# Choosing experts and reading their tables in one stage, heads in two groups

### What does this kernel compute?

```python
def block(hx):
    q = (hx @ w_q).reshape(TOKEN_BLOCK, PEER_HEADS, 2, HALF_KEY)
    s = jnp.einsum('thpd,phkd->thpk', q, sub_keys)
    s1, i1 = lax.top_k(s[:, :, 0], PEER_TOPK)
    s2, i2 = lax.top_k(s[:, :, 1], PEER_TOPK)
    cand = (s1[..., :, None] + s2[..., None, :]).reshape(TOKEN_BLOCK, PEER_HEADS, PEER_TOPK * PEER_TOPK)
    ids = (i1[..., :, None] * N_KEYS + i2[..., None, :]).reshape(TOKEN_BLOCK, PEER_HEADS, PEER_TOPK * PEER_TOPK)
    top_s, pos = lax.top_k(cand, PEER_TOPK)
    eid = jnp.take_along_axis(ids, pos, axis=-1)
    g = jax.nn.softmax(top_s.astype(jnp.float32), axis=-1).astype(hx.dtype)
    act = jax.nn.gelu(jnp.einsum('td,thkd->thk', hx, u_tab[eid]))
    return jnp.einsum('thk,thkd->td', g * act, v_tab[eid])
```

### Which lines change?

Both phases become one, select_experts, and the 8 heads are taken in two groups of four (G = 2, HG = 4). A step of the loop is now a pair of tokens (r and r + 40) with the 64 picks each of one group: steps 0 to 39 take the picks of heads 0 to 3, steps 40 to 79 those of heads 4 to 7. There are still 80 steps of 128 gathered rows of u and 128 of v. pick_one has two columns of the identity, each broadcast over 64 columns; weigh writes two columns of act_out, 40 apart; the weights have two columns a step, of which the half of the partitions that isn't the token's is zero.

All 16 scores are kept (`scores` has 2 * H places) and TensorE no longer waits for VectorE's ranking; its score matmul has one PSUM buffer in place of two. h2 is transposed after round 3. The exponentials of heads 0 to 3 stand on ScalarE behind rounds 5, 8, 11 and 13, the turning of the first group's picks on TensorE behind the product of round 14. VectorE ranks heads 0 to 3 ahead of the loop. Heads 4 to 7 are cut in five parts each, and one part is done at the end of each of the steps 0 to 19 on VectorE; their exponentials are on ScalarE behind the gelu of the step. At step 19 the ids of the second group are made; TensorE turns them inside spread_h(20). GpSimd waits for ids_ready at steps 0 and 40.

The core of the diff:

```diff
-            phase(top_experts, nc, io, ws, h2, picks)
-            phase(experts_own, nc, io, h2, picks, x1[:], gate2)
+            phase(select_experts, nc, io, ws, h2, picks, x1[:], gate2)
...
+GROUPS_OF_HEADS, TURN_AT, EXP_AT = 2, 14, {5: 0, 8: 1, 11: 2, 13: 3}
...
+        PARTS = 5
+        part_at = lambda t: (HG + t // PARTS, t % PARTS) if t < (H - HG) * PARTS else None
+        ids_at = lambda t: (t + 1) // (HG * PARTS) if t < (H - HG) * PARTS and (t + 1) % (HG * PARTS) == 0 else None
...
+            sync.dma_start(keys[:], io["sub_keys"]).then_inc(const_loaded, 16)
+            sync.dma_start(iota[:], io["iota"][0:NO, 0:TOPK]).then_inc(const_loaded, 16)
+            sync.dma_start(ident[:], io["ident"]).then_inc(ident_loaded, 16)
+            ws.load(sync)
...
-            pool.wait_ge(ids_ready, 1)
-            for t in range(NO):
+            for t in range(STEPS):
                 s = t % SLOTS
+                if t % NR == 0:
+                    pool.wait_ge(ids_ready, t // NR + 1)
...
+            def turn_picks(g):
+
+                pe.wait_ge(normed, (g + 1) * HG)
+                flat = picks[:, 2, g * HG:(g + 1) * HG, :].rearrange("p h k -> p (h k)")
+                for j in range(G):
+                    rows = slice(j * NPK, (j + 1) * NPK)
+                    of_token = ident[0:NO, j * NR:(j + 1) * NR]
+                    pe.matmul(ids_ps(g)[rows, :], ids_f[:, g, :], of_token, start=True, stop=True)
+                    last = pe.matmul(weights_ps(g)[rows, :], flat, of_token, start=True, stop=True)
+                last.then_inc(turned, 1)
...
+                if r == 3:
+                    pe.wait_ge(ident_loaded, 16)
+                    for k in range(KT):
+                        last = pe.transpose(o_ps[:, k // 4, (k % 4) * P:(k % 4 + 1) * P], h2[:, k, :], ident[:])
+                    last.then_inc(h_turned, 1)
+                if r == TURN_AT:
+                    turn_picks(0)
+            scores_of(2 * H - 1)
+            pe.wait_ge(s_copied, 2 * H)
+            pe.wait_ge(ids_ready, 1)
+            pe.wait_ge(weights_ready, 1)
...
+                    if half and t and ids_at(t - 1):
+                        g = ids_at(t - 1)
+                        turn_picks(g)
+                        pe.wait_ge(ids_ready, g + 1)
+                        pe.wait_ge(weights_ready, g + 1)
...
+            def exp_of(i):
+                act.wait_ge(shifted, i + 1)
+                if i >= 2:
+                    act.wait_ge(normed, i - 1)
+                act.activation(soft[:, i % 2], shift[:], ACT.Exp).then_inc(exp_done, 1)
...
+                if part_at(t) and part_at(t)[1] == 3:
+                    exp_of(part_at(t)[0])
+                if ids_at(t):
+                    take_weights(ids_at(t))
...
+            def part_of(i, part):
+                if part < 2:
+                    rank_keys(i, part)
+                elif part == 2:
+                    rank_pairs(i)
+                elif part == 3:
+                    places_of(i)
+                else:
+                    settle(i)
...
+            for i in range(HG):
+                for part in range(PARTS):
+                    part_of(i, part)
+            take_ids(0)
...
+                if part_at(t):
+                    part_of(*part_at(t))
+                if ids_at(t):
+                    take_ids(ids_at(t))
```

More of the change, by code:

```diff
@@ L1897, in top_experts @@
         tok = lambda n, *shape, dt=F32: ctx.enter_context(nc.sbuf_tensor("t_" + n, [NO, *shape], dt))
[L1898 to L1964, removed]
@@ L2056, in experts_own @@
-def experts_own(nc, io, h2, picks, x1, gate2):
-    SLOTS = 4
-    HALF_D = D // 2
-    with ExitStack() as ctx:
         sb = lambda s, *shape, dt=F32: ctx.enter_context(nc.sbuf_tensor("e_" + s, [P, *shape], dt))
         sem = lambda s: nc.alloc_semaphore("e_" + s)
-        ident = sb("ident", P)
-        ids_f = ctx.enter_context(nc.sbuf_tensor("e_ids_f", [NO, P], F32))
-        ids, weights = sb("ids", NO, dt=U32), sb("weights", NO)
+        ws.stage(2 * H)
+        keys, q, ident = sb("keys", 2 * H, N_KEYS), sb("q", 2, NO), sb("ident", P)
@@ L2113, in _, with scores_of @@
         def _(pe):
[L2114 to L2123 removed]
+            pe.wait_ge(const_loaded, 32)
+            pe.wait_ge(widened, 1)
+            def scores_of(r):
+                pe.wait_ge(q_copied, r + 1)
+                if r >= 1:
+                    pe.wait_ge(s_copied, r)
+                pe.matmul(s_ps, q[:, r % 2, :], keys[:, r, :], start=True, stop=True).then_inc(scored_keys, 1)
+            def turn_picks(g):
[7 more added lines that the diff above has]
+                last.then_inc(turned, 1)
+            for r in range(2 * H):
+                if r >= 2:
+                    pe.wait_ge(q_copied, r - 1)
+                ws.product(pe, r, q_ps(r), h2, WIDE).then_inc(ws.used, 1)
+                if r >= 1:
+                    scores_of(r - 1)
+                if r == 3:
[9 more added lines that the diff above has]
+            pe.wait_ge(weights_ready, 1)
             def spread_h(t):
@@ L2184, in _, with wait_apart @@
         def _(dve):
-            flat = lambda n: picks[:, n].rearrange("p h k -> p (h k)")
-            dve.tensor_scalar(ids_f[:], flat(0), float(N_KEYS), None, ALU.mult).then_inc(ids_done, 1)
-            dve.wait_ge(ids_done, 1)
-            dve.tensor_tensor(ids_f[:], ids_f[:], flat(1), ALU.add).then_inc(ids_done, 1)
-            dve.wait_ge(turned, 1)
-            dve.tensor_copy(ids[:], o_ps[:, 0, 0:NO]).then_inc(ids_ready, 1)
+            done = [0]
+            used = [0]
+            def wait_apart(semaphore, value):
+                dve.wait_ge(semaphore, value)
+                dve.tensor_copy(carrier[:, used[0] % TOPK:used[0] % TOPK + 1], iota[:, 0:1])
+                used[0] += 1
@@ new lines, in rank_keys, with rank_pairs @@
+            def rank_keys(i, half):
+                wait_apart(s_copied, 2 * i + half + 1)
+                rank(val[:, half], idx[:, half], scores[:, 2 * i + half], rest)
+            grid = (NO, TOPK, TOPK)
+            pairs = lambda t: t[:].rearrange("p (x y) -> p x y", x=TOPK)
+            def rank_pairs(i):
+                dve.wait_ge(step, done[0])
+                finish(dve.tensor_tensor(pairs(cand), val[:, 0, :, None].to_broadcast(grid),
+                                         val[:, 1, None, :].to_broadcast(grid), ALU.add))
+                wait_apart(step, done[0])
+                rank(top, pos, cand[:], cand_rest)
```

252 lines of the change are left out of this document (131 added, 121 removed).

### Where does the old version spend its time?

One profiled execution on the slowest core, in us unless ns is written; L12 is line 12 of the kernel. 1 busy time (PEld: TensorE's weight loads), 2 busy tenths in 40 slices (PEclk: granted clock), 3 DMA queues, 4 the chain that ended last, 5 costly groups with the idle time before them and its releaser, 6 DMA issues. The chain is left out here.

```text
span 2749.8 us, 61224 instructions; the slowest of 8 cores (2725.2 to 2749.8 us)
## 1 busy us (share of the span) xinstructions
PE 2376.3 (86%) x27526; PEld 1993.6 (73%) x27526; DVE 1344.6 (49%) x2409; ACT 621.1 (23%) x1068; POOL 431.6 (16%) x404
## 2 busy tenths in 40 slices
PE   4675989999986999999999967999697769999997
PEld 2555989999974888888888867999597734444443
DVE  4764777777433545555654632100111954444443
ACT  2231211222234444444444410000100100000001
POOL 0101000000002332342232310000000023333331
PEclk9887999999997999999999978999898979999998
DMA  8747777667541001001100016688585479999995
GB/s 273 254 139 243 256 249 259 236 242 259 164 159 41 29 21 48 31 20 48 48 28 22 8 31 217 215 292 292 172 290 191 157 233 341 339 339 339 339 340 185
DMA packets 105892, 507.94 MB, mean 185 GB/s; under 512 B 19376, under 2 KB 32272, under 8 KB 57760
## 3 DMA queue, kind: packets, MB, share of 16 engines
q1 hardware_dynamic: 73408, 311.92, 33.2%
q0 software_dynamic: 24640, 173.62, 18.5%
q10 hardware_dynamic: 7584, 18.48, 1.8%
HBM read 482.49 MB, written 21.50 MB: 183 GB/s over the span
## 5 line engine op out<-in xcount | busy, mean ns | idle before, releaser
L130 PE MATMUL kvr_ps<-h_hi,kvr_w_hi 128*128 128x320 f32 (+1 forms) x1280 | 310.9, 308 | 60.0 <-DVE kvr_w_lo L119 59.3
L2217 DVE CUSTOM_DVE_ANT_0 e_prod<-e_u,e_h_ps 128x1024 f32<-128x1024 f32 x160 | 195.4, 1221 | 278.8 <-DMA e_u<-in_u_tab,e_ids 264.4
L130 PE MATMUL kvr_ps<-h_lo,kvr_w_hi 128*128 128x320 f32 (+1 forms) x1280 | 307.8, 306 | 0.0
L130 PE MATMUL kvr_ps<-h_hi,kvr_w_lo 128*128 128x320 f32 (+1 forms) x1280 | 307.6, 305 | 0.0
L142 DVE CUSTOM_DVE_ANT_0 kvr_prod<-kvr_ada,cond_rows 128x2048 f32<-128x2048 f32 x128 | 292.8, 2288 | 2.2
L2148 PE MATMUL e_o_ps<-e_v,e_act 128*80 128x512 f32 x640 | 287.5, 592 | 0.5 <-DVE e_act L2208 0.5
L130 PEld LDWEIGHTS kvr_ps<-h_hi,kvr_w_hi 128*128 128x128 f32 x1280 | 224.1, 192 | 66.7 <-DVE kvr_w_lo L119 36.1
L130 PEld LDWEIGHTS kvr_ps<-h_hi,kvr_w_lo 128*128 128x128 f32 x1280 | 224.6, 192 | 0.0
L130 PEld LDWEIGHTS kvr_ps<-h_lo,kvr_w_hi 128*128 128x128 f32 x1280 | 224.5, 192 | 0.0
L1317 POOL TENSOR_TENSOR r_m_l<-r_m,r_masks 128x768 f32<-128x768 f32 x80 | 156.2, 1955 | 430.0 <-PE r_bank L916 202.3
L119 DVE TENSOR_TENSOR kvr_w_lo<-kvr_w_raw,kvr_w_hi 128x1024 fp32r<-128x1024 f32 x96 | 117.4, 1223 | 205.2 <-ACT kvr_w_hi L115 205.2
(11 more groups left out here) (354 smaller groups left out, 4000.5 us busy)
## 6 DMA issues: line engine op xcount, KB each, us to landing
own_w<-in_w_own SPq DMA_DIRECT2D x114, 1024.0 KB, 5.5
kvr_ada<-in_w_ada_rows SPq DMA_DIRECT2D x64, 1024.0 KB, 6.4
kvr_w_raw<-in_w_kvr SPq DMA_DIRECT2D x96, 512.0 KB, 7.0
fr_rows<-in_w_ada_rows SPq DMA_DIRECT2D x20, 1024.0 KB, 8.4
s_kv<-kvr_out ACTq DMA_DIRECT2D x32, 416.0 KB, 2.5
fr_ada<-in_w_ada_early SPq DMA_DIRECT2D x12, 1024.0 KB, 11.8
r_kv<-s_kv SPq DMA_DIRECT2D x28, 416.0 KB, 4.0
x_in<-in_x SPq DMA_DIRECT2D x16, 320.0 KB, 12.2
```

What stands on the lines that cost most here:

```text
L130: last = pe.matmul(out[:, bank, 0:t1 - t0], w, x[:, slot * UK + k, t0:t1], start=(slot == 0 and k == 0 and n == 0), stop=(slot == 1 and k ...
L2217: dve.tensor_tensor_reduce(prod[:], u[:, t % SLOTS, half * HALF_D:(half + 1) * HALF_D], h_ps[:, half, :], 1.0, 0.0, ALU.mult, ALU.add, sco ...
```

### How fast was the old version?

| | us |
|---|---|
| median of three timed runs | 2764.59 |
| lowest, highest | 2755.83, 2768.18 |
| the profiled execution, time | 2751.52 |
| its span on the slowest core (core 6) | 2749.8 |
| spans of the other cores | 2725.2 to 2748.0 |
| top_experts, in this trace | about 2112 to 2213 |
| experts_own | about 2213 to 2730 |

### What was predicted before the run?

The loop was taken as bound by its gathers, the stage ahead by VectorE. Terms: -33.9 + 0.5 = -33.4 us from about 2761, giving 2728 us; 8-in-10 range 2716 to 2745.

### Did it help?

Run time went down by 1.1%.

| | before | after |
|---|---|---|
| median of all four runs, us | 2763.71 | 2731.47 |
| median of the undisturbed ones (four, three), us | 2763.71 | 2730.39 |
| lowest and highest of these, us | 2755.83 to 2768.18 | 2729.38 to 2732.54 |
| the profiled execution, time and span, us | 2751.52, 2749.8 | 2732.54, 2730.8 |

The ratio is 0.9885, with a 95% interval of 0.986 to 0.9909: 32 us less (25 to 39), against 33.4 us forecast, and 2731 us against 2728. A second comparison on another chip gives 0.9881 (0.9852 to 0.9909), medians of 2726.2 against 2756.6 us. Some executions were slowed on whole dies by a lower granted clock; the ratios, the medians from here on and the readings are of the others.

What follows compares the result with a forecast made beforehand.

Steps and rivals of the forecast that it cites:

- The bound: Loop over tokens: bound by its gathers, DMA share 0.97, 6.18 us a step; the stage ahead bound by VectorE.
- Rival 5: Loop: gather rate falls by 7% with two tokens from half the heads each, so the time stays 2761 us; 3%.
- The first gather: End of the selection stage: first gather at about 2183.9 in place of 2217.8, a gain of 33.9 us.
- Rival 1: Selection stage: exponentials miss their places, group 0 complete only near 2195, gain 22 us, 2739 us; 7%.
- What is late next: Loop start: first scoring product at 2192.5, 33.7 us earlier than before; even 5 us later hidden by eight gathers in flight.
- Parts in the loop: First 20 steps: VectorE's parts of heads 4 to 7 hide behind the gathers, cost 0; without that cover 42 us.
- step 20, 0.5 us: Loop step 20: TensorE waits for head 7 and turns the second group, 0 to 3.4 us late, taken as 0.5.
- Rival 3: First 20 steps: VectorE's parts not hidden, 42 us and 10 us of table loads paid, 2780 us, slower; 3%.
- The backlog: Loop: the DMA engines have some 12 us of gathers queued, so an issue delayed by less costs nothing.
- Rival 2: First 20 steps: GpSimd's gather issues held up by VectorE, 6.8 us a step, 12 us given back, 2740 us; 5%.
- Rival 4: Loop: TensorE becomes the bound; at granted clock 0.85 the loop takes 44 us more, 2772 us; 4%.
- The marks: Profile signs: first gather 66 us after first product, scoring products spanning 489 to 491 us; wrong if gather starts after 2190.

Runs made afterwards that it cites:

- exp_early: Changed kernel with exponentials of heads 0 to 3 moved behind rounds 2, 5, 8, 10 and the turning behind product 12; ratio to the kernel before 0.9834, median 2708.9 us.
- rank_thrice: Changed kernel with the three ranking parts of each head in the loop done three times; 527.1 us from first gather to last scoring product, against a mean of 501.0.
- four groups: Changed kernel with four groups of two heads, six heads chosen inside the loop; ratio to the kernel before 0.9853, median 2714.9 us.

### Why was the prediction right?

- **The bound.** The loop stayed bound by its gathers: DMA share 0.99 and 0.97, VectorE's wait for u down by 38 us on core 1 and by 39 us in the mean of all profiles and cores (264.0 to 225.3), 42 forecast. Rival 5, a gather rate lower by 7%, would have had to cost the whole gain; the loop is 0.7% longer.
- **The first gather.** Forecast 56.9 us after the first ranking (2183.9 less 2127.0), measured 55.7; the gain was put at 33.9 us and is 34.5. The idle time in head 0 was put at 11 us and is 10.5; exp_early takes it away and gains 10.9 and 9.3 us at the end in its two profiles. The wait of TensorE was put at 5 us and is 4.0. Rival 1 (late turning) did not occur: head 2 did wait for its exponential, but 0.6 us.
- **What is late next.** The first scoring product was forecast 8.6 us after the first gather and comes 8.7 to 9.1 us after it, on core 1 12.7. That the sum came out is luck in part. The last product was put at 3.8 us and took 5.44, at a granted clock of 0.69 (below), so it ended 4.9 us after the first gather and not 3.6; the two scores, their copies and the first half of spread_h(0) were put at 5.0 us and took 3.3 on most cores. As forecast, lateness here costs nothing: exp_early shows it hidden at 16 us.
- **Parts in the loop, "Cost 0", and step 20, 0.5 us.** The loop from first gather to last scoring product is 3.5 us longer (501.0 against 497.5), where 0.5 us was forecast. The parts themselves cost 0.6 us up to step 20, at most some 2 us in all, and step 20 is 0.4 us longer. What the sum left out is that the rest of the loop runs more slowly, 2 us or so in 60 steps; the cause stays open. Rival 3 is far off: 42 us would have had to be lost.
- **The backlog.** "Some 12 us" was wrong by a factor of two: rank_thrice shows 6 us taken up. The landing time of a u gather counts what lies ahead of it, but a v gather waits for its slot until TensorE has combined, and so the backlog is not there in full for both. That reason is argued, not shown.
- **Rival 2.** GpSimd was not held up: the median issue is 0.937 us with VectorE busy 75 of 100 us, against 0.941 before, the DMA share is 0.99, and doubled ranking costs nothing that can be measured. The rule behind this rival is the one of the Trainium skill ("SBUF — State Buffer", section "SBUF: two separate sides") by which a VectorE instruction that takes both of its ports locks GpSimd out until it ends. No run here shows the lock to be worth anything in this loop; how many of the added instructions take both ports was not looked at.
- **Rival 4.** The granted clock of the loop was 0.95 in the first 100 us and 1.00 after. Before it was 0.99 over the whole loop, with 0.96 in its own first 100 us. The step needs 0.92, so the forecast held; its mark of 0.98 for all of the loop was not met in the first fifth. The price of this rival, 44 us in the loop at 0.85, is too high: TensorE's 5.72 us a step were measured at 0.99, which makes it 6.66 us at 0.85 and 39 us.
- **The marks.** The first u gather comes 65 us after the first product on core 1 (2126.7 to 2191.8), 66 forecast. "The first gather starts after 2190" was a mark of being wrong, and as written it was met, at 2191.8. The reason is not in the change: on this core the stages ahead ended 9.2 us later than on core 6 before. The mark should have counted from the first ranking, where 63 us would have been its limit and 55.7 was measured. The first 20 steps take 6.1 us each, under the 6.3 that was the other mark. First to last scoring product was to be 489 to 491 us and is 494, 492 and 490 in the three profiles (489 in both before), so this mark was missed twice.
- **The time.** The gain by the traces is 30.6 us, 2.8 less than the sum: 0.6 us more at the first gather, 3.0 less in the loop, and 0.4 less behind it. The timed runs give 32 us (25 to 39) and can't tell the two apart. The forecast lay 3 us under the median. As the profiled execution of before was the fastest of the four that were known, the choice between the sum against it (2718) and against the median (2731) mattered more than any step of the working: the median was the better base.

### What carries over to other kernels?

Where a stage bound by one engine stands ahead of a loop bound by DMA, cut its work so that the first part is enough to start the stream, and put the rest into the idle time of that engine inside the loop: what counts is when the stream starts, as long as the slots in flight cover the wait for the first consumer. Before shrinking the first part further, compute when the consumer itself can start, whether the slots in flight last until then, and how little the loop can make up (here 6 us, in its first steps); four groups started 19 us earlier than exp_early and ended 5 us later. And look for a wait that an order written by hand brings in: moving four small instructions of ScalarE forward, and the turning with them, gave a third of what the whole change had given.

### What was not expected of the hardware?

The last product of TensorE, 32 matmuls of one form, takes 5.44 us behind an idle time of 4 us, where an equal product takes 3.74 us in steady work, as in this row of TensorE's timeline on the same core:

```profile
2163.89 3.74 PE L1609 MATMUL e_h_ps<-h,own_w 128*128 128x128 f32 x32
```

It is so on every core: over the three profiles of the changed kernel the wait is 4.0 us and the product behind it takes 5.4 to 6.1 us. In exp_early, where TensorE waits 0.24 us at the same place, the product behind it keeps its pace (core 1):

```profile
2166.79 0.32 PE L2000 MATMUL e_h_ps<-e_ident,t_ids_f 80*64 80x40 f32 x4 [0.24 <-DVE t_ids_f L2189]
...
2167.16 3.84 PE L1609 MATMUL e_h_ps<-h,own_w 128*128 128x128 f32 x32
```

The stretches of core 1 of the changed kernel before, in and after the slow product, with the granted clock ahead of the DMA share:

```profile
2187.00:2190.70 3.70, 0.00 (x0) 0.00 (x0) 3.46 (x16) 0.45 (x3) 0.00 (x0) 1.00 0.00 0
2191.20:2196.60 5.40, 5.40 (x36) 5.39 (x34) 2.88 (x5) 0.00 (x0) 3.89 (x4) 0.69 0.36 112
2200.50:2204.00 3.50, 3.17 (x8) 1.99 (x8) 0.00 (x0) 1.37 (x2) 0.80 (x1) 0.62 1.02 318
```

It was at the upper level (2.4 GHz) in the idle time and partly at the lower one (1.2 GHz) in the work behind it: 0.69 is the mean of a stretch with both. The short wait of TensorE thus cost 4.0 us and 1.7 us more after it. On core 1 the clock was low once more a few us later (0.62), which is part of why its first scoring product comes 12.7 us after the first gather.

And the transfer rate of the same gathers scatters: the same 80 steps took 499.2, 500.4 and 503.3 us in three executions of one kernel, not all on one chip, 0.8%. A difference of a few us in such a loop needs more than one profile on each side.
